# Two transformer blocks on one core: sliding-window scores as rounded products, and four smaller moves of work

### Which function is being tuned?

```python
# experts: 32, top 2; blocks of 128 rows, each with its expert's weights
hid = silu(xb @ w_g[e]) * (xb @ w_u[e]);  y = (hid @ w_d[e]) * wb
# sliding window, 4 query heads, 2 key heads, window 128, a sink per head
logits = where(mask, q @ k.T * 64**-0.5 + bias, -inf)
m = max(max(logits), sink);  p = exp(logits - m)
out = (p / (sum(p) + exp(sink - m))) @ v
# fox: causal attention with a decay added to the scores
s = q @ k.T + c_q - c_k
# feed-forward
gate, up = split(norm(x) @ w_up);  f = gelu(conv(gate)) * up
x = x + norm(f @ w_down)
```

### What does the change do?

The title of the change speaks of sliding attention; the diff does more. (1) Sliding attention: queries and keys are split into rounded parts. The high part of a query fills partitions 0 to 63 and its remainder 64 to 127; a key's part stands in both halves, so two products give the whole score. The band too is a high and a low part. The sink is one more column of the scores' bank, and so part of peak and sum. The rows of the first heads are loaded, and the band is split, during the RWKV stage. (2) The first expert's eight weight pieces are loaded during routing, always from expert 0, which is given at least one block; the block's end does not wait for GpSimd's queue to drain; weights are rounded before the rows; the loop's turns are grouped by four, and a whole group is skipped at once. (3) Fox fills half of its buffers before the start, the rest later. (4) Two of the three chains of sums in the up projection that GpSimd made go to VectorE. (5) At the end of the last product, four tiles' additions come before the product's end, and the other four are interleaved.

```diff
 def window_attention(...):
-    nc.tensor.matmul(score_bank(m), qh[:, h % 2, ...], kh[:, h % 2, ...], start=True, stop=False)
-    nc.tensor.matmul(score_bank(m), K.const("flip"), K.window_bias[:, h, 2 * P - width:2 * P], start=False, stop=True)
+    for part in (K.band_hi, K.band_lo):
+        nc.tensor.matmul(K.ps[:, m % 3, 0:width + 2], K.flip_r[:], part[:, h, 2 * P - width:2 * P + 2], start=(part is K.band_hi), stop=False, ...)
+    for part in (k_hi, k_lo):
+        mm = nc.tensor.matmul(score_bank(m)[:, 0:width], q_parts[:, h, queries], part[:, h // 2, keys], start=False, stop=(part is k_lo), ...)
...
-    nc.vector.tensor_reduce(low[:, r:r + 1], score_bank(m), AX, ALU.max)
-    dve.drain()
-    nc.vector.tensor_scalar(low[:, r:r + 1], low[:, r:r + 1], K.sinks[:, h:h + 1], -1.0, ALU.max, ALU.mult)
+    nc.vector.tensor_reduce(low[:, r:r + 1], score_bank(m), AX, ALU.max, negate=True)
...
-    nc.scalar.activation(drop[:, r:r + 1], K.sinks[:, h:h + 1], ACT.Exp, bias=low[:, r:r + 1])
-    nc.scalar.activation(p[:, r, 0:width], score_bank(m), ACT.Exp, ...)
+    nc.scalar.activation(p[:, r, 0:width + 1], score_bank(m), ACT.Exp, ...)
...
 def project_and_route(...):
+    sp.wait_ge(slab_split, KT)
+    experts.load(sp, "w_gate_e", 0, range(4))
+    experts.load(sp, "w_up_e", 0, range(4, 8))
...
 def choose_experts(...):
-    with ExitStack() as scope, nc.Block() as block:
+    with ExitStack() as scope, nc.Block(no_gpsimd_drain=True) as block:
...
 def run_experts(...):     # PE; the same on the other engines
-    with pe.Fori(0, BLOCKS // 2) as i:
-        with pe.If(i < used):
-            step(i, 0)
-        with pe.If(i + 1 < used):
-            step(i, 1)
+    with pe.Fori(0, BLOCKS // 2 // GROUP) as group:
+        with pe.If(group * GROUP < used):
+            with pe.Fori(0, GROUP) as turn:
+                i = group * GROUP + turn
+                with pe.If(i < used):
+                    step(i, 0)
+                    with pe.If(i + 1 < used):
+                        step(i, 1)
...
 def soft_attention(...):  # fox
-    fill(k2, 0.0)
+    fill(k2, 0.0, 0).then_inc(filled, 1)
     if decay is not None:
-        fill(q2, 1.0)
-    dve.drain()
-    dve.sem_inc(filled, 1)
+        fill(q2, 1.0, 0)
...
 def project_and_up(...):  # GpSimd
     for u in range(NH - 1):
         lower(u)
-        chain(u)
+        if u == 0:
+            chain(u)
...
 def ffn_down(...):
-    for t in range(H):
-        add(t)
+                if n > RATED:
+                    rate(n - RATED - 1)
+                    add(n - RATED - 1)
```

More of the change, by code:

```diff
@@ L1440, in finish, with fill @@
                 nc.vector.tensor_tensor(place, out_bank(u), place, ALU.mult).then_inc(finished, 1)
-            def fill(dst, value):
+            def fill(dst, value, i):
                 ones = K.const("ones")[0:HD, 0:1].to_broadcast([HD, S])
-                for n in range(4):
-                    nc.vector.tensor_scalar(dst[other(n % 2), n, :], ones, value, None, ALU.mult)
-            fill(k2, 0.0)
+                for x in range(2):
+                    last = nc.vector.tensor_scalar(dst[other(x), slot(i, x), :], ones, value, None, ALU.mult)
+                return last
+            fill(k2, 0.0, 0).then_inc(filled, 1)
             if decay is not None:
-                fill(q2, 1.0)
-            dve.drain()
-            dve.sem_inc(filled, 1)
+                fill(q2, 1.0, 0)
             for x in range(2):
@@ L1464, in _ @@
                     peaks(u + 2, 0)
+                if u == 0:
+                    fill(k2, 0.0, 1).then_inc(filled, 1)
+                if u == 1 and decay is not None:
+                    fill(q2, 1.0, 1)
                 keep_turned(u)
@@ L1639, in _, with project_and_route @@
             dve.drain()
-def project_and_route(K, srcT, weight, first, x, src, rows, logits):
+def project_and_route(K, srcT, weight, first, x, src, rows, logits, left, experts):
     nc, A = K.nc, K.A
@@ L1656, in project_and_route @@
     with ExitStack() as scope, nc.Block() as block:
-        w, v = K.sb(scope, "wo_w", [P, 2, HALF]), K.sb(scope, "wo_v", [P, 2, HALF])
+        w, v = (left[:, n, :].rearrange("p (b n) -> p b n", b=2) for n in range(2))
         def raw(k):
@@ L1837, with __init__, opening_rooms, place @@
     SLOTS = 12
-    def __init__(self, K, scope):
+    def __init__(self, K):
         self.K = K
-        self.ring = K.sb(scope, "e_ring", [P, self.SLOTS, D])
         self.landed = [K.sem(f"e_landed{s}") for s in range(self.SLOTS)]
-        self.x = K.sb(scope, "e_x", [P, 2, D])
         self.gathered = [K.sem(f"e_gathered{b}") for b in range(2)]
+    def opening_rooms(self, left, right):
+        self.rooms = [left[:, s, :] for s in range(2)] + [right[:, s, :] for s in range(6)]
+    def place(self, scope):
+        ring = self.K.sb(scope, "e_ring", [P, 4, D])
+        self.rooms += [ring[:, s, :] for s in range(4)]
+        self.x = self.K.sb(scope, "e_x", [P, 2, D])
     def expert(self, sp, expert_of_block, n):
@@ L2036, in _ @@
             sp.wait_ge(owned, 1)
[L2037 to L2040, removed]
+            experts.load(sp, "w_gate_e", experts.expert(sp, expert_of_block, 1), range(8, 12))
         @block.scalar
@@ L2118, in _ @@
             used = pool.value_load(pairs[0:1, 0:1], min_val=1, max_val=BLOCKS // 2)
[L2119 to L2125, removed]
+            with pool.Fori(0, BLOCKS // 2 // GROUP) as group:
+                with pool.If(group * GROUP < used):
+                    with pool.Fori(0, GROUP) as turn:
+                        i = group * GROUP + turn
+                        with pool.If(i < used):
+                            pool.wait_ge(turned, i * 2 + 1)
+                            gather(i * 2 + 2, 0)
+                            with pool.If(i + 1 < used):
+                                pool.wait_ge(turned, i * 2 + 2)
+                                gather(i * 2 + 3, 1)
         @block.sync
@@ L2135, in load @@
                 experts.load(sp, name, e, range(slot, slot + 4), n + 1, w_split)
[L2137 to L2145, removed]
+            with sp.Fori(0, BLOCKS // 2 // GROUP) as group:
+                with sp.If(group * GROUP < used):
+                    with sp.Fori(0, GROUP) as turn:
+                        i = group * GROUP + turn
+                        with sp.If(i < used):
+                            load("w_down_e", i * 2, i, 0, 4)
+                            load("w_up_e", i * 2 + 1, i, 0, 8)
+                            with sp.If(i + 1 < used):
+                                load("w_gate_e", i * 2 + 2, i, 1, 0)
+                                load("w_down_e", i * 2 + 1, i, 1, 4)
+                                load("w_up_e", i * 2 + 2, i, 1, 8)
+                                load("w_gate_e", i * 2 + 3, i + 1, 0, 0)
             e = experts.expert(sp, expert_of_block, used * 2 - 1)
@@ L2236, in round_w @@
                 act.wait_ge(consumed, n + 1)
-                nc.scalar.copy(w_hi[:, part, :], experts.ring[:, slot, :]).then_inc(w_rounded, 1)
+                nc.scalar.copy(w_hi[:, part, :], experts.rooms[slot]).then_inc(w_rounded, 1)
             def round_step(i, b, j):
@@ L2279, in _ @@
                 act.sem_inc(stored[b], 16)
-            round_x(0, 0)
-            for j in range(4):
+            for j in range(8):
                 round_w(LEAD + j, j, j, 16)
-            round_x(1, 1)
-            for j in range(4, 8):
-                round_w(LEAD + j, j, j, 16)
+                if j == 2:
+                    round_x(0, 0)
+                if j == 4:
+                    round_x(1, 1)
             act.wait_ge(consumed, LEAD + 3 + used_up)
@@ L2289, in _ @@
             used = act.value_load(pairs[0:1, 0:1], min_val=1, max_val=BLOCKS // 2)
[L2290 to L2294, removed]
+            with act.Fori(0, BLOCKS // 2 // GROUP) as group:
+                with act.If(group * GROUP < used):
+                    with act.Fori(0, GROUP) as turn:
+                        i = group * GROUP + turn
+                        with act.If(i < used):
+                            step(i, 0)
+                            with act.If(i + 1 < used):
+                                step(i, 1)
             for j in range(4):
@@ L2338, in _ @@
             dve.sem_inc(w_split, SLOTS + LEAD)
-            split_x(0, 0)
-            for j in range(4):
+            for j in range(8):
                 split_w(LEAD + j, j, j)
-            split_x(1, 1)
-            for j in range(4, 8):
-                split_w(LEAD + j, j, j)
+                if j == 2:
+                    split_x(0, 0)
+                if j == 4:
+                    split_x(1, 1)
             used = dve.value_load(pairs[0:1, 0:1], min_val=1, max_val=BLOCKS // 2)
[L2346 to L2350, removed]
+            with dve.Fori(0, BLOCKS // 2 // GROUP) as group:
+                with dve.If(group * GROUP < used):
+                    with dve.Fori(0, GROUP) as turn:
+                        i = group * GROUP + turn
```

(122 more changed lines are left out.)

88 lines of the change are left out of this document (56 added, 32 removed).

### Where does the old version spend its time?

One profiled execution on the slowest core, in us unless ns is written; L12 is line 12 of the kernel. 1 busy time (PEld: TensorE's weight loads), 2 busy tenths in 40 slices (PEclk: granted clock), 3 DMA queues, 4 the chain that ended last, 5 costly groups with the idle time before them and its releaser, 6 DMA issues. The chain is left out here.

```text
span 2956.9 us, 42959 instructions
## 1 busy us (share of the span) xinstructions
PE 2694.3 (91%) x14971; PEld 2224.9 (75%) x14971; DVE 2052.3 (69%) x2608; ACT 1345.9 (46%) x2096; POOL 631.2 (21%) x397
## 2 busy tenths in 40 slices
PE   7999996889959999999599988977888899999997
PEld 7787785777858888888487777766777788887886
DVE  6995516865469999999636336646666888887677
ACT  5122326642238888888442213365345333333544
POOL 1232121811001111111234330101102333332000
PEclk9999998899979999999799999988999999999999
DMA  3112227833259999999621322031123132322634
GB/s 117 36 47 83 77 72 268 280 125 127 85 222 407 415 413 414 419 414 415 224 93 50 87 64 79 4 129 30 30 96 126 50 86 86 86 80 81 235 110 154
DMA packets 268896, 474.24 MB, mean 160 GB/s; under 512 B 34805, under 2 KB 153764, under 8 KB 268740
## 3 DMA queue, kind: packets, MB, share of 16 engines
q1 hardware_dynamic: 240316, 406.00, 38.6%
q10 hardware_dynamic: 19576, 36.18, 3.3%
q0 software_dynamic: 8848, 29.96, 3.0%
HBM read 379.73 MB, written 92.35 MB: 160 GB/s over the span
## 5 line engine op out<-in xcount | busy, mean ns | idle before, releaser
L2310 DVE TENSOR_TENSOR e_w_lo<-e_ring,e_w_hi 128x1024 fp32r<-128x1024 f32 x384 | 447.3, 1223 | 47.0 <-ACT e_w_hi L2237 47.0
L2237 ACT CAST e_w_hi<-e_ring 128x1024 fp32r<-128x1024 f32 x384 | 377.4, 1049 | 35.2 <-PE banks L2170 28.3
L2168 PE MATMUL banks<-e_w_hi,e_xT_hi 128*128 128x512 f32 x512 | 203.2, 397 | 0.0
L2170 PE MATMUL banks<-e_w_hi,e_xT_lo 128*128 128x512 f32 x512 | 200.2, 391 | 0.0
L2169 PE MATMUL banks<-e_w_lo,e_xT_hi 128*128 128x512 f32 x512 | 200.1, 391 | 0.0
L1127 DVE SCALAR_TENSOR_TENSOR conv<-x_first,vectors,conv 128x1024 f32<-128x1024 f32 x120 | 185.5, 1546 | 9.7 <-issue 0.9
L1101 POOL TENSOR_TENSOR p_w_lo<-p_w,p_w_hi 128x1024 fp32r<-128x1024 f32 (+1 forms) x48 | 107.0, 2230 | 325.0 <-ACT p_w_hi L1025 315.5
L2111 POOL COPY e_pick<-expert_index 128x1 int32 x31 | 64.5, 2082 | 417.3 <-PE banks L2161 407.0
L957 PE MATMUL banks<-h_hi,p_w_hi 128*128 128x512 f32 x352 | 141.7, 402 | 0.9 <-POOL p_w_lo L1101 0.9
L958 PE MATMUL banks<-h_lo,p_w_hi 128*128 128x512 f32 x352 | 139.7, 397 | 0.0
L959 PE MATMUL banks<-h_hi,p_w_lo 128*128 128x512 f32 x352 | 139.6, 397 | 0.0
(11 more groups left out here) (676 smaller groups left out, 7411.6 us busy)
## 6 DMA issues: line engine op xcount, KB each, us to landing
e_ring<-in_w_gate_e_dram SPq DMA_DIRECT2D x128, 512.0 KB, 6.5
e_ring<-in_w_up_e_dram SPq DMA_DIRECT2D x128, 512.0 KB, 6.8
e_ring<-in_w_down_e_dram SPq DMA_DIRECT2D x128, 512.0 KB, 5.6
u_w<-in_ffn_w_up_dram SPq DMA_DIRECT2D x44, 512.0 KB, 5.7
expert_results<-nothing SPq DMA_DIRECT2D x1, 16384.0 KB, 51.5
expert_results<-e_y ACTq DMA_DIRECT2D x32, 512.0 KB, 7.7
p_w<-in_w_in_dram SPq DMA_DIRECT2D x24, 512.0 KB, 3.6
t_raw<-in_ffn_w_down_dram SPq DMA_DIRECT2D x11, 1024.0 KB, 7.3
```

The lines of the kernel that those rows point to most:

```text
L2168: mm(bank, xT_hi[:, b, k, :], w_hi[:, part, cols], start=(k == 0), stop=False)
L2170: last = mm(bank, xT_lo[:, b, k, :], w_hi[:, part, cols], start=False, stop=(k == KT - 1))
L2237: nc.scalar.copy(w_hi[:, part, :], experts.ring[:, slot, :]).then_inc(w_rounded, 1)
L2310: tt(w_lo[:, part, :], experts.ring[:, slot, :], w_hi[:, part, :].bitcast(F32), ALU.subtract).then_inc(w_split, 1)
```

### How fast was the old version?

| what | value |
|---|---|
| time, median of 3 (lowest to highest) | 2963.32 us (2958.59 to 2963.47) |
| the profiled execution's own time, its span | 2958.72 us, 2956.9 us |
| busy: TensorE, VectorE, ScalarE, GpSimd | 91%, 69%, 46%, 21% |
| mean granted TensorE clock | 0.954 |
| expert loop, 868 to 1446 us: TensorE busy, DMA share | 567.74 of 578 us, 0.98 |
| sliding attention, 1934 to 1996 us: TensorE, ScalarE, VectorE busy | 53.06, 42.47, 32.58 of 62 us |

### What was expected?

TensorE, busy 91% of the span, was taken as the bound, so only its waits and removed products pay. Savings of 7 + 5 + 12 + 3 + 5 + 5 = 37 us gave 2926 us, between 2908 and 2943.

### What happened to the run time?

New time over old: 0.995, so faster.

The kernel with the change takes 2946.49 us (median of 5 runs, 2940.96 to 2947.48), the kernel before 2960.17 us beside it (5 runs, 2956.96 to 2963.47). The ratio is 0.995 with a 95% interval of 0.9935 to 0.9964: faster by some 15 us (2960 x 0.005; the two medians lie 13.7 us apart), where 37 were forecast. Differences in time are taken from such ratios from here on. The profiled execution took 2947.26 us, its span is 2945.4 us.

What follows compares the result with a forecast made beforehand.

Steps and rivals of the forecast that it cites:

- Experts, forecast 7 + 5 us: Expert stage: earlier weight loading and rounding save 7 us of the opening wait and ramp; skipping four turns saves 5 of 6.1.
- The strongest rival: Expert loop: deeper nesting costs 3 us in each of 16 turns, 48 us, giving 2974 us; slower overall had chance 0.05.
- Sliding attention, forecast 12 us: Sliding attention: four rounded products cut 0.92 us per block to 0.48, at most 14 us over 32; 12 counted.
- Fox, forecast 3 us: Fox start: the 9.3 us wait for decay rows begins behind eight fills; only two must now come first, saving 3 us.
- Up projection, forecast 5 us: Up projection: of 12.4 us of waits for the sums, one behind GpSimd's chain, 5 us are saved.
- End, forecast 5 us: Last product: with four additions taken out of the queue and the rest interleaved, VectorE finishes some 5 us sooner.

### Why was the prediction right in its direction and wrong in its size?

The forecast was 2926 us (2908 to 2943), 37 us less than before; measured were 2946.49 us, some 15 less. **The main cause of the outcome is that the experts' part keeps its 10 us, while the sliding part's 11 us are nearly all eaten one stage earlier, by a stop of TensorE that goes with the part's own tiny transfers.** With the experts' part alone the kernel took 2950.84 us against 2960.58, with the sliding part alone 2960.26. With the whole change, but the sinks brought as one short row per partition and copied into place by ScalarE, it took 2937.0 us against 2960.58: inside the forecast's range. Bringing the sinks as single elements of 4 bytes costs about 10 us (25 less than before without it, 15 with it). Of the 22 us that are missing from the forecast some 10 are these; some 9 more are three small moves of work (fox's fills, the sums of the up projection, the end) that were forecast at 13 us and show about 4 in the traces. With these three put back as before the kernel took 2949.2 us, 13 less than before the change: what they bring lies within the interval.

- **The term that was missing.** The prediction priced the new work of the RWKV stage at nothing, and no term of its sum stands for transfers there. That stage grew from 107.3 to 114.9 us. The two columns of sinks make 1024 packets of 4 bytes, which run for some 9.5 us; a load of 16 KB of instructions comes while they run, and TensorE stands still for 6.1 us with no semaphore to wait for. With the sinks copied the same place shows 0.71 us, and the stage takes 106.4; with twice the packets there are two stops of 10 us together, and the stage takes 123.3. The stop is not always as long: it took 6.1 us with the change, 3.8 without the three small moves and 9.2 with the sliding part alone, all with the same two transfers, and each time TensorE went on 1.2 to 1.5 us after the load of 16 KB had landed. The rest of the loss goes with a lower granted clock. Here are the first 6.3 us behind the stop with the change, and at the same place with the sinks copied (us, busy time of TensorE, its weight loads, VectorE, ScalarE and GpSimd with their instructions, then the granted clock, the DMA share and GB/s):

```profile
1842.50:1848.80 6.30, 6.28 (x81) 5.44 (x82) 4.28 (x6) 0.86 (x2) 0.00 (x0) 0.50 0.01 3
```

```profile
1834.90:1841.20 6.30, 5.78 (x135) 5.11 (x137) 5.42 (x9) 1.53 (x4) 0.00 (x0) 1.00 0.01 3
```

  After standing still TensorE runs at 1.2 GHz and ends 81 matmuls, without the stop at 2.4 GHz and 135; the 54 that are missing are some 2.5 us at the faster pace (an estimate: 54 / 135 x 6.3). Over the whole stage the mean granted clock is 0.90, 0.87, 0.92 and 0.83 of 2.4 GHz in the kernel before, with the change, with the sinks copied and with twice the packets (same columns):

```profile
1817.90:1925.20 107.30, 98.06 (x2354) 81.17 (x2354) 70.72 (x178) 39.29 (x84) 13.82 (x14) 0.90 0.09 18
```

```profile
1811.00:1926.00 115.00, 99.21 (x2354) 82.42 (x2354) 72.25 (x179) 40.31 (x86) 14.66 (x14) 0.87 0.17 35
```

```profile
1810.20:1916.70 106.50, 96.33 (x2354) 79.77 (x2354) 72.10 (x180) 40.55 (x87) 14.65 (x14) 0.92 0.18 38
```

```profile
1809.10:1932.50 123.40, 104.88 (x2354) 86.81 (x2354) 72.64 (x180) 40.37 (x86) 14.64 (x14) 0.83 0.16 32
```

- **Experts, forecast 7 + 5 us: right in size, the reason in part open.** The stage fell from 618.9 to between 606.5 and 607.7 us in the five kernels that have the new experts' part, 11 to 12 us. The first rows are now waited for 5.2 us instead of 11.2, and the exit from the loop costs TensorE 1.2 instead of 6.1. The forecast put the opening wait down to the memory that the weights took from the gather of the first rows. The gather did become faster, as its rows before and after show (form, number, us from issue to landing):

```profile
e_x<-expert_rows,expert_index POOLq DMA_INDIRECT x2, 8.2
```

```profile
e_x<-expert_rows,expert_index POOLq DMA_INDIRECT x2, 5.1
```

  But the row of the kernel before names no transfer as what ended the wait: it names TensorE's own sequencer at L1892, the line of the routing block, whose end no longer waits for GpSimd after the change. What the earlier weights and what the shorter block end brought was not measured apart. The strongest rival, that the deeper nesting of the loop would cost 3 us in each turn, did not come about: from first to last matmul the loop took 579.2 us instead of 583.7.
- **Sliding attention, forecast 12 us: right in its stage.** The stage with its opening fell from 77.0 to 66.3 us when only this part was changed. The four rounded products take 0.57 us per piece instead of the 0.48 reckoned, since in the piece shown the first takes 0.21 us to the next start and the others 0.12.
- **Fox, forecast 3 us: wrong.** The step that failed was to count a wait that ends earlier as time won. The first wait fell from 9.3 to 6.2 us, and is now ended by ScalarE's rounding of the keys. But fox's products then took 89.7 us instead of 86.4: 3.1 us won, 3.3 given back. About 1.4 of these are longer waits: 2.6 instead of 1.5 us for the next queries, whose split on VectorE now waits 0.9 us for ScalarE's rounding, and 4.6 instead of 4.3 us in all for ScalarE after that. The other 2 are longer matmuls at a lower granted clock (71.4 us busy at 0.89 instead of 69.4 at 0.92 over the stage). That these come from the fills, half of which now lie later in VectorE's queue, is not shown: without the three small moves, so with the old fills, the stage took 88.7 us, with 72.3 us busy at 0.89.
- **Up projection, forecast 5 us: about 2.** The wait for the sums fell only from 12.4 to 11.1 us. The chains that left GpSimd went into VectorE's queue, and the row still ends with VectorE's split of the sums (u_sum_lo). That the new place in that queue is why so little was won is likely, but no run shows it. The stage took 559.3 and 559.4 us with the new chains, 560.6 to 562.2 without.
- **End, forecast 5 us: about 2.** Behind TensorE's last matmul the span ends 5.3 us earlier (8.7 us instead of 14.0), as forecast. But the matmuls of the last product take 4.2 us longer (218.2 instead of 214.0), and all of it in their last 74: after 850 of 924 both traces are 194.7 us into the stage. That is where the four additions were pulled forward to, and VectorE's queue is full there: between 2914.6 and 2925.3 us its splits and the additions of 1.28 us each follow one another without a pause. The step that failed is that VectorE was taken to have room there. Over both, the last stage takes 227.0 to 227.3 us instead of 228.0 to 229.3.

What stays open: experts 11, sliding 10.7, up projection 2 and end 2 make 26 us; less the RWKV stage's 7.6 it is 18, and 15 are measured. That lies within the interval (11 to 19 us). The differential attention could hold the rest: it took 156.2 to 157.7 us in three traces with the later fill, and 149.0, 150.9, 153.7 and 157.4 in four without. One profile each does not settle whether the fill costs anything there.

### What carries over to other kernels?

A transfer is to be priced by its packets, not by its bytes, and not only by who waits for it: 4 KB in elements of 4 bytes took longer than 512 KB in long rows, TensorE did not wait for it, and still the engine on the critical path stopped while it ran, because a load of instructions came late. That both compete for the same DMA engines would explain it, but the traces name only queues, so this is not shown. A wait named "issue" of several microseconds in straight code is a sign to look for what the DMA queues were carrying at that time. And work moved ahead or put off on an engine that feeds the bottleneck is worth only what is left once the next wait behind it and the new place have taken their share: three such moves here were forecast at 13 us and show about 4 in the traces.

### What did the runs show of the hardware that was not expected?

- 1024 packets of 4 bytes took 9.4 us from issue to landing (some 107 in a microsecond), while the DMA share over the 9.5 us in which they ran was 0.07: the share does not show such a queue. The Trainium skill ("DMA: Bandwidth & Descriptors", section "Rules for kernel authors") says that a non-contiguous last dimension becomes one descriptor per element; this trace agrees, with its packets of 4 bytes.
- While they ran, a 16 KB instruction load came at 1840.17 us that had come at 1832.56 with the sinks copied, and TensorE stopped for 6.1 us. The trace with the sinks copied is 2.1 us ahead at that place, so the load was some 5.5 us late. The Trainium skill ("Runtime: NRT & Kernel Launch", section "Instruction fetch mechanics") describes instructions as refilled in blocks of 16 KiB over a DMA queue of the engine's own, with a cost that is mostly hidden. The size agrees with the packets here, and the cost was hidden to 0.71 us without the tiny packets; with them it was not. That the late packet was TensorE's own is inferred from the times, in five stops of four kernels: TensorE went on 1.2 to 1.5 us after the packet's end. The trace names the queue, not the engine.
- The same program text of differential attention took between 149.0 and 157.4 us in four profiled executions, so a single profile cannot judge a change of a few microseconds in that stage.
